# K and Q norms in a hybrid block kernel: sums of squares taken on ScalarE per head, in place of VectorE's sums over squared tiles

## The chip, the cores and the metric

The kernel runs on all 8 cores of one Trainium2 chip. Each core computes one of the 8 sequences of the batch and talks to no other core. The metric is the device time in microseconds (us) of the slowest core. Engines are named as in the profile: PE is TensorE, DVE is VectorE, ACT is ScalarE, POOL is GpSimd, SP is SyncE.

## The reference

Per sequence of 4096 positions with 1024 channels, in short:

```
h = rmsnorm(x);  z = h @ w_in          # B_c, C_c, V_c, Q, K, V_a, two gates
y_c = (B_c * causal_conv3(C_c * V_c)) @ w_conv_out
q, k: 4 heads x 2 sub-heads x 64 channels
q = rope(rmsnorm_64(q));  k = rope(rmsnorm_64(k))     # norm over each 64 channels
y_a = diff_attention(q, k, v) @ w_attn_out            # block-causal
x = x + (sig(gate_c) * y_c + sig(gate_a) * y_a) @ w_o
x = x + (silu(h2 @ Wg) * (h2 @ Wu)) @ w_down,  h2 = rmsnorm(x)
```

The norm of Q and K needs, for every position, 8 sums of 64 squares each (8 sub-heads) for Q and 8 for K. These sums are what the change is about.

## The kernel before

The sequence is worked in 8 passes of 512 positions, numbered 0 to 7. `whole_order` writes one list of steps by hand, and each engine's program walks the same list in order and does its part of each step, so every engine is a queue in this order, and semaphores join them.

A step K, V or Q (with pass j and tile 0 to 3) multiplies 128 positions by 512 columns of the weights: eight matmuls (L643) into one PSUM bank. The kernel has three such banks, `bank0` to `bank2`, and every step that opens one takes the next in turn, so **each bank is taken again three opening steps later**. A step CV is one 128-channel tile of the conv branch (matmuls at L657; in threes: c, v, b), GA is a gate, TK/TQ are transposes of a finished K or Q tile (L651), TO a transpose of attention output (L733). S are score matmuls (L708, two parts at a time), P the products with V (L725).

What happens to a K or Q tile after its matmuls:

- ACT, L770: squares the bank's 128x512 values into `scrQ`, which is two rows of the tile `scrM` (the profile calls it scrM).
- DVE, after the semaphore `zs` of that square: L981 (bank times cosine table, into `scrZ`), L984 and L986 (the two rotated halves into `rot`). The end of L986 frees the bank (semaphore `z`). Then L988 sums the squares by 64 into `ss8`, and L992 adds `rot` to `scrZ`.
- Once per four tiles (steps RK and RQ) DVE turns the 32 sums into reciprocal roots, eight small operations in `rsqrt` (L856 to L872). Steps YK and YQ (L1005) scale the rotated tile; then PE transposes it (TK, TQ) and ACT copies it to `kT` or `qT` (L778).

In the list, the K tiles of a pass alternate with V tiles (ACT copies these at L787). The Q tiles come later, with transposes and conv tiles between: TK0, Q0, YK2, TK1, CV4, Q1, YK3, TK2, CV5, Q2, CV6, TK3, Q3, CV7, CV8, RQ, and then GA0, CV9, YQ0, YQ1, GA1. From pass 1 on, the end of the attention of the pass before is spread over these steps, with its last head's steps OH (DVE L1090 to L1098, ACT squares L846), ON (DVE `rsqrt` and L1106) and TO. The conv's part on DVE is L1024, L1026, L1027, two of L1031, and L1037; its c tiles begin with ACT's copy L793.

Of the kernel before, what the change touches and what calls it, by code (L numbers as in the profile page):

```python
# [11 lines left out]
AF = mybir.ActivationFunctionType  # L12
ALU = mybir.AluOpType
AX = mybir.AxisListType
# [5 lines left out]
NST = S // T  # L20
# [370 lines left out]
def build_program():  # L391
    nc = bass.Bass("TRN2", target_bir_lowering=False, dynamic_dma_scratch_size=4096)
# [12 lines left out]
    with contextlib.ExitStack() as es:  # L405
# [4 lines left out]
        sm = {n: es.enter_context(nc.semaphore("s_" + n)) for n in SEMS}  # L410
# [28 lines left out]
        ss8 = sb("ss8", [128, 2, 3, 32], F32)  # L439
# [7 lines left out]
        scrQ = scrM[:, 1:3, :]  # L447
# [31 lines left out]
        def bank(*key):  # L479
            return banks[tb.bank[key][0]]  # L480
# [255 lines left out]
        def act_program():  # L736
            ac = Once(nc.scalar, sm)
# [9 lines left out]
            for kind, j, i in tb.order:  # L747
                key = (kind, j, i)
                if key in G:
                    done = G[key] + 1  # L750
                if kind == "NS":
# [3 lines left out]
                    else:  # L755
                        ac.wait_ge("sqx", 4 * j + i)
                    nc.scalar.activation(out=x_junk(j, i), in_=x_tile(j, i), func=AF.Square,
                                         accum_out=small[:, SM_SS + i:SM_SS + i + 1]).then_inc(sm["sqx"], 1)
# [6 lines left out]
                elif kind in ("K", "Q"):  # L765
                    n = 8 * j + i + (4 if kind == "Q" else 0)
                    ac.wait_ge("pe_d", done)
                    ac.wait_ge("rq", 12 * (n // 4) + i - 1 if i >= 2 else 12 * (n // 4 - 1) + 3 + i)
                    ac.wait_ge("bg", NFC * (j - 1))
                    nc.scalar.activation(out=scrQ[:, n % 2, :], in_=bank(*key)[:], func=AF.Square).then_inc(sm["zs"], 1)  # L770
                elif kind in ("TK", "TQ"):
                    bv = bank_bf(*key)[:, 0:512].rearrange("p (c k) -> p c k", c=4)
                    c0 = j * T + i * 128
# [26 lines left out]
                elif kind == "GA":  # L800
                    ac.wait_ge("pe_d", done)
                    if i >= 3:
                        ac.wait_ge("am", 8 * j + i - 2)
                    else:
                        ac.wait_ge("rq", 24 * min(j + 2, NST) - 8)
                        ac.wait_ge("bg", NFC * j)
                    nc.scalar.activation(out=scrM[:, i % 3, :], in_=bank(*key)[:], func=AF.Tanh, bias=hb[:, 8 + i:9 + i],  # L807
                                         scale=0.5).then_inc(sm["ta"], 1)
# [34 lines left out]
                elif kind == "OH":  # L843
                    for c in range(4):
                        ac.wait_ge("oc", 16 * (4 * j + i) + 4 + c)
                        nc.scalar.activation(out=oS[:, c, 1, 0:128], in_=oS[:, c, 0, 0:128], func=AF.Square,  # L846
                                             accum_out=nrm[:, 1, 0, 4 + c:5 + c]).then_inc(sm["osq"], 1)

        def dve_program():
            ve = Once(nc.vector, sm)  # L850

            def rsqrt(name, n0, src, scale, v, y, u, eps=None):
                yi, vi = y.bitcast(I32), v.bitcast(I32)
                inc = sm[name]
                if eps is None:
                    nc.vector.tensor_scalar(out=v, in0=src, scalar1=scale, scalar2=EPS, op0=ALU.mult, op1=ALU.add).then_inc(inc, 1)  # L856
                else:
                    nc.vector.scalar_tensor_tensor(out=v, in0=src, scalar=scale, in1=eps, op0=ALU.mult, op1=ALU.add).then_inc(inc, 1)
                ve.wait_ge(name, n0 + 1)
                nc.vector.tensor_scalar(out=yi, in0=vi, scalar1=-0.5, scalar2=float(0x5F1FFFF9), op0=ALU.mult, op1=ALU.add).then_inc(inc, 1)  # L860
                ve.wait_ge(name, n0 + 2)
                nc.vector.tensor_tensor(out=u, in0=y, in1=y, op=ALU.mult).then_inc(inc, 1)
                ve.wait_ge(name, n0 + 3)
                nc.vector.tensor_tensor(out=u, in0=u, in1=v, op=ALU.mult).then_inc(inc, 1)
                ve.wait_ge(name, n0 + 4)
                nc.vector.scalar_tensor_tensor(out=y, in0=u, scalar=-2.38924456, in1=y, op0=ALU.add, op1=ALU.mult).then_inc(inc, 1)
                ve.wait_ge(name, n0 + 5)
                nc.vector.tensor_tensor(out=u, in0=y, in1=y, op=ALU.mult).then_inc(inc, 1)
                ve.wait_ge(name, n0 + 6)
                nc.vector.scalar_tensor_tensor(out=u, in0=u, scalar=NWT_K, in1=v, op0=ALU.mult, op1=ALU.mult).then_inc(inc, 1)  # L870
                ve.wait_ge(name, n0 + 7)
                nc.vector.scalar_tensor_tensor(out=y, in0=u, scalar=1.5 * NWT_C, in1=y, op0=ALU.add, op1=ALU.mult).then_inc(inc, 1)  # L872
                ve.wait_ge(name, n0 + 8)
# [54 lines left out]
            for kind, j, i in tb.order:  # L928
                key = (kind, j, i)
# [8 lines left out]
                elif kind == "N":  # L938
                    ve.wait_ge("pe_d", done)
                    nc.vector.tensor_tensor(  # L940
                        out=h1[:, j % 2, :, i * 128:(i + 1) * 128], in0=bank_bf(*key).rearrange("p (c k) -> p c k", c=8),
                        in1=cst[:, C_GMIX:C_GMIX + 8].unsqueeze(2).to_broadcast([128, 8, 128]), op=ALU.mult).then_inc(sm["h1"], 1)
                elif kind == "TB":
# [19 lines left out]
                    for qk, c0 in ((1, C_KN), (0, C_QN)):  # L963
                        for kd in range(2):
                            g = (cst[:, c0:c0 + 64] if kd == 0 else gsw[:, qk, :]).rearrange("p (h d) -> p h d", h=2)
# [5 lines left out]
                elif kind in ("K", "Q"):  # L971
                    q = kind == "Q"
# [12 lines left out]
                                            in1=t1[:, 0:32].unsqueeze(1).to_broadcast([128, 8, 32]), op=ALU.mult).then_inc(sm["ro"], 1)  # L985
                    nc.vector.tensor_tensor(out=r3[:, :, 32:64], in0=b3[:, :, 0:32],  # L986
                                            in1=t1[:, 32:64].unsqueeze(1).to_broadcast([128, 8, 32]), op=ALU.mult).then_inc(sm["z"], 1)
                    nc.vector.tensor_reduce(out=ss8[:, q, 0, 8 * i:8 * i + 8], in_=scrQ[:, n % 2, :].rearrange("p (g d) -> p g d", g=8),  # L988
                                            axis=AX.X, op=ALU.add).then_inc(sm["rq"], 1)
                    ve.wait_ge("ro", 3 * n + 2)  # L990
                    ve.wait_ge("z", n + 1)
                    nc.vector.tensor_tensor(out=z, in0=z, in1=rot[:], op=ALU.add).then_inc(sm["ro"], 1)  # L992
                elif kind in ("RK", "RQ"):
                    q = kind == "RQ"
                    n0 = 12 * (2 * j + q)
                    ve.wait_ge("rq", n0 + 4)
                    rsqrt("rq", n0 + 4, ss8[:, q, 0, :], 1.0 / 64, ss8[:, q, 1, :], ss8[:, q, 2, :], ss8[:, q, 0, :])
                elif kind in ("YK", "YQ"):
                    q = kind == "YQ"
                    n = 8 * j + i + 4 * q  # L1000
# [183 lines left out]
```

## Time and profile before

| | before |
|---|---|
| device time, median of 3 runs (lowest to highest) | 2383.56 us (2380.15 to 2383.97) |
| the profiled execution's own time | 2384.8 us |
| its span, slowest core (core 2) | 2383.7 us |
| spans of the 8 cores | 2368.9 to 2383.7 us |
| PE busy | 2214.2 us (93%) |
| DVE busy | 1081.7 us (45%) |
| ACT busy | 1045.5 us (44%) |

The span runs from the first to the last instruction of a core. A busy PE is not PE at its peak, since matmuls are pipelined and their ends are modelled. In lists of instructions, the bracket behind a row is the idle time of the engine just before that instruction and what released it.

### The profile page before, as it was taken

The page shows a single profiled execution, that of the slowest core. Times are in us where ns is not written, and L with a number is a line of the kernel's source. Part 1 is how long each engine was busy: PE and PEld are TensorE (multiplying, and loading weights), DVE is VectorE, ACT ScalarE, POOL GpSimd, SP SyncE. Part 2 cuts the span into 40 slices and gives each one's busy share as a digit, 9 for nine tenths or more (in the row PEclk, how much of TensorE's full clock was granted, in tenths as well). Part 3 has the DMA queues.
Part 4 walks back from the last instruction along what each step waited for, and adds up shares of the span by engine and source line. Part 5 has one row for each costly group of instructions (what it writes and reads, how often), then busy time and mean ns, then how long its engine had stood idle before and what let it go on. Part 6 is the DMA issues. An engine that isn't in the chain of part 4 may idle for free.

```text
span 2383.7 us, 47963 instructions; the slowest of 8 cores (2368.9 to 2383.7 us)
## 1 busy us (share of the span) xinstructions
PE 2214.2 (93%) x17024; PEld 1155.6 (48%) x17024; DVE 1081.7 (45%) x2492; ACT 1045.5 (44%) x1761; POOL 113.1 (5%) x140
## 2 busy tenths in 40 slices
PE   4688898789998999989999999999999999999899
PEld 2243444345544555545554455554555545555344
DVE  5667353464437444464435543355433463222342
ACT  3353342334433445435544455544555546665110
POOL 1000210001000100001000000000000001000100
PEclk9799899899999999999999999999999999999999
DMA  9482999648774634635444443444434434224654
GB/s 195 115 230 44 225 191 184 206 132 221 199 208 157 195 133 139 194 122 178 131 158 147 149 155 125 151 142 154 142 116 143 150 115 146 95 81 127 214 170 149
DMA packets 120841, 371.16 MB, mean 156 GB/s; under 512 B 13344, under 2 KB 14240, under 8 KB 120480
## 3 DMA queue, kind: packets, MB, share of 16 engines
q1 hardware_dynamic: 109264, 327.70, 42.8%
q0 software_dynamic: 11344, 40.38, 11.0%
q8 instruction: 143, 2.34, 0.4%
q14 instruction: 90, 0.74, 0.1%
HBM read 341.81 MB, written 66.58 MB: 171 GB/s over the span
## 4 chain that ended last, share of the span: by engine, by line
PE 74%; DMA 9%; DVE 8%; issue 5%; ACT 3%; SPq 1%; DVEq 0%; POOL 0%; ACTq 0%; POOLq 0%
PE bank L690 25%; PE bank L657 11%; PE ob L725 10%; PE bank L697 9%; PE sc L708 6%; PE bank L643 5%; DMA out<-xr 3%; PE bank L674 3%; DMA Vs<-wblk 2%; PE bank L668 2%; PE bank L662 2%; DMA xr<-xT 2%; ACT Pb L834 1%; DMA wsc<-wS 1%; DVE scrU L1031 1%
## 5 line engine op out<-in xcount | busy, mean ns | idle before, releaser
L690 PE MATMUL bank<-h,wS 128*128 128x512 bf16 x2816 | 647.6, 380 | 3.0 <-DVE h L1066 1.6
L834 ACT ACTIVATE Pb<-sc 128x768 bf16<-128x768 f32 (+3 forms) x576 | 519.4, 949 | 246.3 <-PE sc L708 245.2
L690 PEld LDWEIGHTS bank<-h,wS 128*128 128x128 bf16 x2816 | 265.6, 98 | 283.1 <-issue 5.6
L657 PE MATMUL bank<-h,wS 128*128 128x512 bf16 x1600 | 382.8, 387 | 20.3 <-ACT kT L778 8.8
L725 PE MATMUL ob<-Vs,Pb 128*128 128x129 bf16 x4224 | 334.0, 221 | 9.7 <-ACT oS L842 9.5
L697 PE MATMUL bank<-big,wS 128*128 128x512 bf16 x1408 | 329.9, 384 | 9.2 <-DVE xr L1084 8.5
L725 PEld LDWEIGHTS ob<-Vs,Pb 128*128 128x128 bf16 x4224 | 261.6, 98 | 105.8 <-issue 20.1
L1071 DVE SCALAR_TENSOR_TENSOR scrM<-scrM,bank 128x512 f32<-128x512 f32 x176 | 120.8, 687 | 317.8 <-ACT scrM L827 317.6
L657 PEld LDWEIGHTS bank<-h,wS 128*128 128x128 bf16 x1600 | 152.1, 99 | 206.7 <-issue 47.9
L827 ACT ACTIVATE scrM<-bank 128x512 f32<-128x512 f32 x176 | 104.8, 596 | 250.9 <-PE bank L690 246.6
L697 PEld LDWEIGHTS bank<-big,wS 128*128 128x128 bf16 x1408 | 134.3, 99 | 153.6 <-issue 18.5
L708 PE MATMUL sc<-qT,kT 64*128 64x128 bf16 x4224 | 170.1, 218 | 8.9 <-ACT Pb L834 6.0
L1079 DVE TENSOR_TENSOR big<-bank,scrM 128x512 bf16<-128x512 f32 x176 | 121.7, 692 | 124.4 <-PE bank L690 117.5
L708 PEld LDWEIGHTS sc<-qT,kT 64*128 64x128 bf16 x4224 | 119.3, 94 | 121.0 <-issue 117.6
L643 PE MATMUL bank<-wS,h 128*128 128x512 bf16 x576 | 138.2, 388 | 17.7 <-DVE rot L986 9.6
L602 POOL TENSOR_TENSOR scrM<-scrM 128x512 f32<-128x512 f32 x56 | 71.0, 1268 | 1685.4 <-ACT scrM L814 1684.8
L1084 DVE SCALAR_TENSOR_TENSOR xr<-bank,xr 128x512 f32<-128x512 f32 x64 | 44.2, 691 | 208.9 <-PE bank L697 181.0
L674 PE MATMUL bank<-mixT,wS 128*128 128x512 bf16 x512 | 118.9, 381 | 6.5 <-DVE mixT L1050 2.5
L807 ACT ACTIVATE scrM<-bank,small 128x512 f32<-128x512 f32 x64 | 44.0, 687 | 138.0 <-PE bank L657 132.2
L1058 DVE SCALAR_TENSOR_TENSOR big<-bank,xr 128x512 f32<-128x512 f32 x56 | 38.7, 692 | 132.8 <-PE bank L674 86.2
L981 DVE TENSOR_TENSOR scrZ<-bank,tabs 128x512 f32<-128x512 f32 x64 | 44.2, 690 | 111.5 <-ACT scrM L770 111.2
L643 PEld LDWEIGHTS bank<-wS,h 128*128 128x128 bf16 x576 | 54.8, 100 | 80.7 <-issue 28.2
(140 smaller groups left out, 1743.9 us busy)
## 6 DMA issues: line engine op xcount, KB each, us to landing
wS<-wsc SPq DMA_DIRECT2D x400, 512.0 KB, 3.9
wS<-wblk POOLq DMA_DIRECT2D x65, 512.0 KB, 10.4
wsc<-wS SPq DMA_DIRECT2D x49, 512.0 KB, 8.8
xr<-xT SPq DMA_DIRECT2D x64, 256.0 KB, 5.1
xr<-x1s SPq DMA_DIRECT2D x64, 256.0 KB, 4.3
out<-xr SPq DMA_DIRECT2D x64, 256.0 KB, 4.5
x1s<-big SPq DMA_DIRECT2D x56, 256.0 KB, 5.4
xs<-x SPq DMA_DIRECT2D x26, 512.0 KB, 4.5
```

What stands on the lines that cost most here:

```text
L602: nc.gpsimd.tensor_tensor(out=scrM[:, 0, :], in0=scrM[:, 0, :], in1=scrM[:, 1 + i % 2, :], op=ALU.add).then_inc(sm["xa"], 1)
L643: ins = nc.tensor.matmul(bank(*key)[:], lhsT=h1[:, j % 2, k, i * 128:(i + 1) * 128], rhs=w512(b0 + k // 4, j, k % 4), start=(k == 0), stop ...
L657: ins = nc.tensor.matmul(bank(*key)[:], lhsT=w_(hf, j, o + k), rhs=h1[:, j % 2, k, :], start=(k == 0), stop=(k == 7))
L674: ins = nc.tensor.matmul(bank(*key)[:], lhsT=w_(H_WO + i // 2, j, (i % 2) * 8 + k), rhs=mixT[:, k, :], start=(k == 0), stop=(k == 7))
L690: ins = nc.tensor.matmul(bank(*key)[:], lhsT=w_(H_GU + i, j, o + k), rhs=h2[:, k, :], start=(k == 0), stop=(k == 7))
L697: ins = nc.tensor.matmul(bank("D", j, i)[:], lhsT=w_(H_DN + m // 16, turn(kind, j, i), m % 16), rhs=big[:, k, :], start=(k == 0), stop=(k ...
L708: ins = nc.tensor.matmul(sc[k % 2][:, n, m * 128:(m + 1) * 128], lhsT=kT[n * 64:(n + 1) * 64, h, kt * 128:(kt + 1) * 128], rhs=qT[n * 64:( ...
L725: ins = nc.tensor.matmul(ob[:, n * 129:(n + 1) * 129], lhsT=Pb[:, i % 4, n, m * 128:(m + 1) * 128], rhs=Vs[:, kt, h, 0:129], start=(is_fir ...
L827: nc.scalar.activation(out=scrM[:, i % 3, :], in_=bank(*key)[:], func=AF.Tanh, scale=0.5).then_inc(sm["tf"], 1)
L834: nc.scalar.activation(out=Pb[:, k % 4, :, 0:w], in_=sc[k % 2][:, :, 0:w], func=AF.Exp, scale=0.125).then_inc(sm["ex"], 1)
L1071: nc.vector.scalar_tensor_tensor(out=scrM[:, i % 3, :], in0=scrM[:, i % 3, :], scalar=1.0, in1=bank(*key)[:], op0=ALU.add, op1=ALU.mult).t ...
L1079: nc.vector.tensor_tensor(out=big[:, i, :], in0=bank(*key)[:], in1=scrM[:, i % 3, :], op=ALU.mult).then_inc(sm["bg"], 1)
```

## The change

ACT no longer squares a K or Q tile in one instruction. It squares it in eight pieces of 64 columns, each with an accumulator output that writes one column of `ss8`. DVE's sum (L988) is dropped. The semaphore `zs`, for which DVE's L981 waits, is raised behind the eighth piece. RK and RQ wait for `zs` of their fourth tile in place of the DVE sum, and the waits of ACT on the former sums go: what was read from `scrQ` is not read any more.

```
                     ac.wait_ge("pe_d", done)
-                    ac.wait_ge("rq", 12 * (n // 4) + i - 1 if i >= 2 else 12 * (n // 4 - 1) + 3 + i)
+                    ac.wait_ge("rq", 8 * (n // 4 - 1))
                     ac.wait_ge("bg", NFC * (j - 1))
-                    nc.scalar.activation(out=scrQ[:, n % 2, :], in_=bank(*key)[:], func=AF.Square).then_inc(sm["zs"], 1)
+                    for g in range(8):
+                        ins = nc.scalar.activation(out=scrQ[:, n % 2, g * 64:(g + 1) * 64], in_=bank(*key)[:, g * 64:(g + 1) * 64],
+                                                   func=AF.Square, accum_out=ss8[:, n // 4 % 2, 0, 8 * i + g:8 * i + g + 1])
+                    ins.then_inc(sm["zs"], 1)
...
                     else:
-                        ac.wait_ge("rq", 24 * min(j + 2, NST) - 8)
                         ac.wait_ge("bg", NFC * j)
...
-                    nc.vector.tensor_reduce(out=ss8[:, q, 0, 8 * i:8 * i + 8], in_=scrQ[:, n % 2, :].rearrange("p (g d) -> p g d", g=8),
-                                            axis=AX.X, op=ALU.add).then_inc(sm["rq"], 1)
                     ve.wait_ge("ro", 3 * n + 2)
                     ve.wait_ge("z", n + 1)
...
-                    n0 = 12 * (2 * j + q)
-                    ve.wait_ge("rq", n0 + 4)
-                    rsqrt("rq", n0 + 4, ss8[:, q, 0, :], 1.0 / 64, ss8[:, q, 1, :], ss8[:, q, 2, :], ss8[:, q, 0, :])
+                    n0 = 8 * (2 * j + q)
+                    ve.wait_ge("zs", n0 // 2 + 4)
+                    rsqrt("rq", n0, ss8[:, q, 0, :], 1.0 / 64, ss8[:, q, 1, :], ss8[:, q, 2, :], ss8[:, q, 0, :])
```

ACT's queue in the Q steps of a middle pass, before (L770 is the square, L793 a conv copy, L778 the copy of a transposed K tile, L842 the copy of attention output, L846 the four squares of OH):

```order
L793 COPY scrU<-bank 128x512
L778 COPY kT<-bank 128x4x128
L770 ACTIVATE scrM<-bank 128x512
L778 COPY kT<-bank 128x4x128
L842 COPY oS<-ob 128x258
L770 ACTIVATE scrM<-bank 128x512
L846 ACTIVATE oS,nrm<-oS 128x128 x4
L778 COPY kT<-bank 128x4x128
L770 ACTIVATE scrM<-bank 128x512
```

The same place with the change (the lines are numbered three or two higher):

```order
L796 COPY scrU<-bank 128x512
L781 COPY kT<-bank 128x4x128
L771 ACTIVATE scrM,ss<-bank 128x64 x8
L781 COPY kT<-bank 128x4x128
L844 COPY oS<-ob 128x258
L771 ACTIVATE scrM,ss<-bank 128x64 x8
L848 ACTIVATE oS,nrm<-oS 128x128 x4
L781 COPY kT<-bank 128x4x128
L771 ACTIVATE scrM,ss<-bank 128x64 x8
```

Nothing changes its place; each square has become eight pieces with the same neighbours. DVE's queue from Q0 to the conv tile behind it, in the same pass, before:

```order
L981 TENSOR_TENSOR scrZ<-bank,tabs 128x512
L984 TENSOR_TENSOR rot<-bank,tabs 128x8x32
L986 TENSOR_TENSOR rot<-bank,tabs 128x8x32
L988 TENSOR_REDUCE ss<-scrM 128x8
L992 TENSOR_TENSOR scrZ<-scrZ,rot 128x512
L1005 TENSOR_TENSOR yq<-scrZ,ss 128x512
L1024 TENSOR_TENSOR scrU<-bank,scrU 128x512
L1026 COPY halo<-scrU 128x2
L1027 TENSOR_SCALAR scrU<-scrU,cst_sb 128x512
L1031 SCALAR_TENSOR_TENSOR scrU<-scrU,cst_sb 128x512 x2
```

And with the change:

```order
L983 TENSOR_TENSOR scrZ<-bank,tabs 128x512
L986 TENSOR_TENSOR rot<-bank,tabs 128x8x32
L988 TENSOR_TENSOR rot<-bank,tabs 128x8x32
L992 TENSOR_TENSOR scrZ<-scrZ,rot 128x512
L1005 TENSOR_TENSOR yq<-scrZ,ss 128x512
L1024 TENSOR_TENSOR scrU<-bank,scrU 128x512
L1026 COPY halo<-scrU 128x2
L1027 TENSOR_SCALAR scrU<-scrU,cst_sb 128x512
L1031 SCALAR_TENSOR_TENSOR scrU<-scrU,cst_sb 128x512 x2
```

The sum is gone, and the add L992 now stands directly behind the product on which it depends.

## Rows read from the trace of the kernel before

**Rows 1.** The page's chain that ended last, by engine.

```profile
PE 74%; DMA 9%; DVE 8%; issue 5%; ACT 3%; SPq 1%; DVEq 0%; POOL 0%; ACTq 0%; POOLq 0%
```

**Rows 2.** Instructions by line and shape: busy us, mean ns, idle before.

```profile
L834 ACT ACTIVATE Pb<-sc 128x1024 bf16<-128x1024 f32 x400 | 394.5, 1021 | 145.8 <-PE sc L708 145.3
...
L988 DVE TENSOR_REDUCE ss<-scrM 128x8 f32<-128x512 f32 x64 | 43.3, 676 | 0.0
...
L770 ACT ACTIVATE scrM<-bank 128x512 f32<-128x512 f32 x64 | 38.1, 596 | 116.6 <-PE bank L643 116.5
L846 ACT ACTIVATE oS<-oS 128x128 f32<-128x128 f32 x128 | 38.0, 298 | 95.8 <-DVE oS L1098 95.8
...
L846 ACT ACTIVATION_READ_ACCUMULATOR oS<-oS 128x1 f32 x128 | 23.9, 187 | 0.0
```

**Rows 3.** Timeline of pass 5's OH squares: start us, us, engine, line.

```profile
1310.90 0.29 ACT L846 ACTIVATE oS<-oS 128x128 f32<-128x128 f32 x1
1311.10 0.19 ACT L846 ACTIVATION_READ_ACCUMULATOR oS<-oS 128x1 f32 x1
1311.19 0.29 ACT L846 ACTIVATE oS<-oS 128x128 f32<-128x128 f32 x1
```

**Rows 4.** Timeline of the Q steps of pass 5.

```profile
1300.20 0.60 ACT L770 ACTIVATE scrM<-bank 128x512 f32<-128x512 f32 x1 [1.20 <-PE bank L643]
...
1300.97 0.69 DVE L981 TENSOR_TENSOR scrZ<-bank,tabs 128x512 f32<-128x512 f32 x1 [3.76 <-ACT scrM L770]
...
1301.91 0.42 DVE L986 TENSOR_TENSOR rot<-bank,tabs 128x256 f32<-128x256 f32 x1
...
1302.74 1.89 PE L643 MATMUL bank<-wS,h 128*128 128x512 bf16 x8
1302.83 0.68 DVE L992 TENSOR_TENSOR scrZ<-scrZ,rot 128x512 f32<-128x512 f32 x1
...
1304.90 0.48 DVE L1027 TENSOR_SCALAR scrU<-scrU,cst_sb 128x512 f32<-128x512 f32 x1
1305.49 1.61 DVE L1031 SCALAR_TENSOR_TENSOR scrU<-scrU,cst_sb 128x512 f32<-128x512 f32 x2
1307.01 0.69 DVE L981 TENSOR_TENSOR scrZ<-bank,tabs 128x512 f32<-128x512 f32 x1
...
1308.51 1.89 PE L643 MATMUL bank<-wS,h 128*128 128x512 bf16 x8 [1.75 <-DVE rot L986]
...
1312.59 1.89 PE L657 MATMUL bank<-h,wS 128*128 128x512 bf16 x8 [2.20 <-ACT kT L778]
...
1316.76 0.38 PE L733 MATMUL bank<-ident,onq 128*128 128x128 bf16 x4 [2.06 <-DVE rot L986]
...
1319.79 0.69 DVE L981 TENSOR_TENSOR scrZ<-bank,tabs 128x512 f32<-128x512 f32 x1 [1.63 <-ACT scrM L770]
...
1325.43 0.69 DVE L1037 TENSOR_TENSOR byT<-bank,scrU 128x512 bf16<-128x512 f32 x1
...
1326.27 1.02 PE L657 MATMUL bank<-h,wS 128*128 128x512 bf16 x4 [0.49 <-DVE byT L1037]
```

**Rows 5.** Timeline of the K steps of pass 5.

```profile
1282.92 0.41 DVE L986 TENSOR_TENSOR rot<-bank,tabs 128x256 f32<-128x256 f32 x1
...
1284.19 3.62 PE L643 MATMUL bank<-wS,h 128*128 128x512 bf16 x16
```

**Rows 6.** Timeline of pass 0: PE's wait at Q0.

```profile
56.88 3.57 PE L643 MATMUL bank<-Vs,h 128*128 128x512 bf16 x8 [5.13 <-DMA Vs<-wblk]
```

**Rows 7.** PE's waits over the span: total us, times, longest.

```profile
PE bank L733 <- DVE onq L1106: 18.5, 8, 4.4
PE bank L643 <- DVE rot L986: 11.9, 9, 1.8
...
PE bank L657 <- ACT kT L778: 8.8, 4, 2.2
...
PE bank L733 <- DVE rot L986: 6.8, 4, 2.1
```

**Rows 8.** Stretches of passes 5 and 7: us, busy by engine, granted clock, DMA.

```profile
1272.00:1327.00 55.00, 48.40 (x352) 24.78 (x350) 38.78 (x94) 22.39 (x42) 0.00 (x0) 1.00 0.38 122
...
1876.00:1940.00 64.00, 58.96 (x464) 31.00 (x463) 41.80 (x103) 28.51 (x50) 0.00 (x0) 0.97 0.38 118
```

## The prediction

> **What bounds the kernel now.** I read the page first: PE is busy 93% of the span, DVE 45%, ACT 44%. So neither the 43 us of sums that DVE loses nor the work that ACT gains counts by its total; it counts where PE waits. The chain that ended last says where to look: 74% of it runs over PE, 8% over DVE, 3% over ACT [rows 1]. PE's waits then name the places: the transpose of attention output for `onq` (18.5 us), banks for the end of L986 (11.9 and 6.8 us), a bank for ACT's copy of kT (8.8 us) [rows 7]. L986 is the end of a K or Q tile's work on its bank. The timeline of the Q steps of pass 5 shows how these waits hang together [rows 4]: DVE is idle for 3.76 us until Q0's square is done, starts at 1300.97, and then works nearly without a pause until Q2's bank is free. PE waits 1.75, 2.20 and 2.06 us in that stretch, each time for something that stands in DVE's queue or behind it (the kT copy stands in ACT's queue behind OH's squares, which wait for DVE). At Q3 DVE is idle again, 1.63 us, until the square is done. **In the Q steps the path is Q0's square, then DVE, then Q3's square, then DVE.** The change lengthens the squares and shortens DVE.
>
> **The square.** One instruction of 128x512 takes 596 ns [rows 2], and L981 starts 0.17 us behind its end (1300.20 and 0.60, then 1300.97) [rows 4]. Eight pieces of 64 columns with an accumulator stand in its place. The nearest rows are OH's squares of 128 columns, which have such an output: the piece of 298 ns is followed by a read of the accumulator, 187 ns [rows 2]. They overlap: the read starts 0.20 us after its piece, and the next piece 0.09 us after the read [rows 3]. A column costs (1021 - 596) / 512 = 0.83 ns [rows 2], so a piece of 64 columns is 0.05 us shorter than one of 128: 0.15 us to its read and 0.09 us on, 0.24 us. Eight of them end 7 x 0.24 + 0.15 + 0.19 = 2.02 us after their start: **1.42 us more per tile**. I take this value, since the rows are the same instruction on the same engine. The bounds: with the reads hidden altogether, 0.15 us a piece, the extra is 7 x 0.15 + 0.34 - 0.60 = 0.79 us. With pieces that wait for each other's end, 0.22 + 0.19 = 0.41 us each, it is 2.7 us. If 64 columns pace as 128 do (0.29 us), it is 1.8 us.
>
> The Trainium skill ("ScalarE: Activation LUTs", Rules for kernel authors) speaks against cutting a tile up: it budgets about 0.3 us for each ACTIVATE and 0.83 ns per element. The 0.83 agrees with the column cost worked out above. By that rule eight pieces would be 2.8 us, an extra of 2.2 us, and the total would be an estimated 2428 us; the trace's 0.29 us for a piece with its read speaks for the lower sum.
>
> **DVE.** The sum takes 676 ns [rows 2], but does not save as much. Before, L992 starts 0.50 us after L986's end (1302.33 to 1302.83), with the sum between. Now it stands behind an instruction that it needs; such a pair starts 0.11 us apart (L1027 ends at 1305.38, L1031 starts at 1305.49) [rows 4]. **Saved: 0.39 us per tile.** If the dependent start costs nothing it is 0.50, and I see no reason for a loss.
>
> **Walk through the Q steps of pass 5** [rows 4].
> - Q0: DVE starts 1.42 us later. L986 ends at 1303.75, not 1302.33. Q1 takes this bank and starts 0.15 us after it is free (as 1308.51 stands to L986's end, 1307.01 + 1.35), so at 1303.90 in place of 1302.74: PE loses 1.16 us that it did not lose before.
> - DVE reaches Q1's L981 1.42 - 0.39 = 1.03 us later, at 1308.04. Q1's squares are 1.16 later at their start, from about 1305.95, and done at 1307.97, with 0.17 us behind them 1308.14. So L981 is 1.13 us late, and Q2's matmuls too.
> - Behind it 0.39 us are gained: OH, the kT copy, TK2's bank and Q2's squares are 0.74 us late. Q2's longer squares are covered, since DVE has YK3, CV5 and ON before Q2's L981. TO and Q3 are 0.74 us late. The loss at Q1 has been paid back in part by shorter waits.
> - Q3: DVE was idle for its square, so the 1.42 us come in full: 2.16 late, and 1.77 after the add. L1037 of CV8 frees GA1's bank, for which PE waited 0.49 us already: GA1 is 1.77 us late. From there PE goes on as before. **Pass 5 costs 1.8 us.**
>
> **The other passes.** Passes 3, 4, 6 and 7 show the same pattern in their timelines, 4 and 6 with the same three waits: five passes, 9 us. In passes 1 and 2 little attention lies between the tiles, and tile after tile releases the next; I count four squares on the path of each, 4 x (1.42 - 0.39) = 4.1, and 4.5 with what the banks add: 9 us (an estimate, by the waits in their timelines). Pass 0 has two squares on its path; what is lost in its K steps goes into the 5.13 us that PE waits for a weight there [rows 6]: 1 us. K tiles elsewhere are covered: in pass 5 K2's bank is free at 1283.33 and taken at 1284.19 + 1.73 = 1285.92 [rows 5], 2.6 us, more than 1.42. If attention work did not lie between them, this cover would be about a microsecond short. ACT's queue has room: the pieces add some 1.4 x 64 = 90 us to 1045. Exps queued behind them are late by up to 1.4 us, with 2 us and more in hand.
>
> **The clock.** In pass 5 the granted clock stays at 1.00 (2.4 GHz) in spite of three waits, in the like stretch of pass 7 it is 0.97 [rows 8], which is 0.03 x 64 = 2 us at the lower level. Longer waits may let it fall in one or two more passes. I add 3 us.
>
> **Sum.** 9 + 9 + 1 + 3 = 22 us on the profiled execution's 2384.8, 2406.8. That execution is 1.2 us above the median of the three runs (2383.56), so I forecast **2405 us**, 0.9% slower.
>
> **Rivals.**
> - *The pieces do not overlap* (2.7 us extra). Then Q1's squares are no longer covered: 2.7 at Q0, Q1 starts 2.44 late, its L981 3.7, Q2's 3.9, GA1 6.2. Five passes 31, passes 1 and 2 some 20, pass 0 3, clock 6: 2443 us. At the pace of 128 columns (1.8 us) it is 3.0 a pass and 2416 in all. For it: a bank as source, and accumulator outputs that follow each other with nothing between. Against: the 0.29 us of rows 3. Chance for above 2420: 15%.
> - *Within 0.2%, since the covers hold.* With reads hidden (0.79 us) the Q steps lose 2 x 0.79 - 3 x 0.39 = 0.4 us a pass, all in all 5 us and no clock: 2388 us. It also comes so if PE's waits for other things take up the loss, as in pass 0. 14%.
> - *Faster: DVE's relief decides.* In the Q steps the path holds two squares and three sums; the point is 2x = 3 x 0.39, x = 0.58 us, so eight pieces in under 1.2 us. At 0.9 us for eight (x = 0.3) a pass gains 0.6 us, the whole 5 us: 2378 us. For it: DVE's queue is on the path for 8% of it. Against: ACTIVATE to read alone is 0.15 us a piece. 7%.
>
> **Chances.** The forecast case, from 2391 to 2420, has 64%. What a measurement of this kernel can tell from no change is about 0.2%, 4.8 us. Slower by more: 64 + 15 = 79%, and 1 from the edge of the second rival, 80; within, 13; faster, 7. The range for 8 in 10 takes the forecast case and the nearer half of both neighbours: 2389 to 2432 us.
>
> **What would show it.** Right: 512 pieces and 512 reads, with 0.24 us from piece to piece and L983 (the former L981) some 2.2 us after the first piece; DVE's add 0.11 us behind the rotated product; in pass 5 a new wait of PE at Q1 of about 1.2 us, and GA1 1.8 us later against the pass's start; ACT busier by 90 us, DVE's busy time down by some 43. Wrong: pieces at 0.15 or 0.41 us, a Q1 without a wait, a K tile whose bank PE waits for in passes 3 to 7, or exps that hold up P or S.

## The result, and the profile after

| | before | after |
|---|---|---|
| median of four runs, us | 2381.86 | 2396.99 |
| ratio (95% interval) | | 1.0059 [1.004, 1.0079] |
| profiled execution, us | 2384.8 | 2396.92 |
| median span of the cores, us (die 0, die 1) | 2372.5, 2374.0 | 2388.7, 2388.7 |

The change makes the kernel slower by 0.6%, 14 us. The forecast was 2405 us, 21 more than before, with 2391 to 2420 as its case: the direction and the case are right, the size is half as large again as measured. In some runs a pair of cores or a whole die shows a lower granted clock than the rest and sets the time; the ratio leaves out only the worst of these, and since they were more frequent in the runs of before, the ratios of the experiments come out too low by up to 0.7%, so that I judge by the **core median**, the median span of the cores at the usual clock, of which a difference is good to 1 to 2 us.

Two lines of the page of after: busy time by engine, and the chain that ended last.

```profile
PE 2213.2 (92%) x17024; PEld 1154.6 (48%) x17024; DVE 1050.2 (44%) x2428; ACT 1120.7 (47%) x2721; POOL 113.0 (5%) x140
...
PE 74%; DVE 8%; DMA 7%; issue 5%; ACT 4%; SPq 1%; DVEq 0%; ACTq 0%; POOL 0%; POOLq 0%
```

ACT is busier by 75 us (1045.5 before; 90 predicted), DVE less by 31.5 (1081.7 before; 43 predicted). The chain is PE for 74%, as in [rows 1], and ACT's share has gone from 3 to 4%. The pieces, their reads and DVE's first product, by line and shape, against [rows 2]:

```profile
L771 ACT ACTIVATE scrM<-bank 128x64 f32<-128x64 f32 x512 | 106.5, 238 | 108.0 <-PE bank L643 107.8
...
L983 DVE TENSOR_TENSOR scrZ<-bank,tabs 128x512 f32<-128x512 f32 x64 | 44.2, 690 | 149.6 <-ACT scrM L771 149.6
...
L771 ACT ACTIVATION_READ_ACCUMULATOR scrM<-bank 128x1 f32 x512 | 104.5, 224 | 0.2
```

512 pieces and 512 reads. The means of 238 and 224 ns mustn't be added up: they overlap. DVE's idle time ahead of the first product is the plain mark of a later square: 149.6 us, 111.2 before.

The timeline of pass 5 (start us, us, engine, line, idle before and its releaser) answers to [rows 4]. Q0's square starts at 1306.91 here and at 1300.20 there, so 6.71 is to be taken off.

```profile
1306.91 0.22 ACT L771 ACTIVATE scrM<-bank 128x64 f32<-128x64 f32 x1 [1.20 <-PE bank L643]
...
1307.15 0.20 ACT L771 ACTIVATION_READ_ACCUMULATOR scrM<-bank 128x1 f32 x1
...
1307.26 0.21 ACT L771 ACTIVATE scrM<-bank 128x64 f32<-128x64 f32 x1
...
1307.46 0.22 ACT L771 ACTIVATE scrM<-bank 128x64 f32<-128x64 f32 x1
1307.56 0.20 ACT L771 ACTIVATION_READ_ACCUMULATOR scrM<-bank 128x1 f32 x1
1307.65 0.22 ACT L771 ACTIVATE scrM<-bank 128x64 f32<-128x64 f32 x1
...
1308.54 0.25 ACT L771 ACTIVATION_READ_ACCUMULATOR scrM<-bank 128x1 f32 x1
...
1308.96 0.69 DVE L983 TENSOR_TENSOR scrZ<-bank,tabs 128x512 f32<-128x512 f32 x1 [4.43 <-ACT scrM L771]
...
1309.90 0.42 DVE L988 TENSOR_TENSOR rot<-bank,tabs 128x256 f32<-128x256 f32 x1
1310.42 0.69 DVE L992 TENSOR_TENSOR scrZ<-scrZ,rot 128x512 f32<-128x512 f32 x1
1310.46 1.89 PE L643 MATMUL bank<-wS,h 128*128 128x512 bf16 x8 [0.84 <-DVE rot L988]
...
1314.61 0.68 DVE L983 TENSOR_TENSOR scrZ<-bank,tabs 128x512 f32<-128x512 f32 x1
...
1316.10 1.89 PE L643 MATMUL bank<-wS,h 128*128 128x512 bf16 x8 [1.75 <-DVE rot L988]
...
1319.79 1.89 PE L657 MATMUL bank<-h,wS 128*128 128x512 bf16 x8 [1.80 <-ACT kT L781]
...
1323.95 0.38 PE L733 MATMUL bank<-ident,onq 128*128 128x128 bf16 x4 [2.05 <-DVE rot L988]
...
1324.17 3.30 PE L643 MATMUL bank<-wS,h 128*128 128x512 bf16 x8
...
1334.75 0.69 DVE L1037 TENSOR_TENSOR byT<-bank,scrU 128x512 bf16<-128x512 f32 x1
...
1335.59 3.61 PE L657 MATMUL bank<-h,wS 128*128 128x512 bf16 x16 [0.87 <-DVE byT L1037]
```

The pieces follow each other by 0.20 us (1307.26, 1307.46, 1307.65), and each read but the first of this tile starts 0.10 us behind its piece. From the first piece to the last read's end it is 1.75 us in most tiles, x = 1.15 more than the single square. In Q0 the second piece comes 0.35 us behind the first, and the tile takes 1.88 us: so x is 1.28 there. That 0.13 us is found in Q0 of passes 3 to 7, in some K tiles and in two others, on all cores alike, and also with 32 and 128 columns; the pieces without a read (no_read, below) have it in no tile. Its cause stays open.

The new wait of PE is there, at Q1: 1310.46, 0.84 us. Against [rows 4], each step is late by:

| step | predicted | measured |
|---|---|---|
| Q0's first product (L983) | 1.42 | 1.28 |
| Q1's matmuls | 1.16 | 1.01 |
| Q1's first product (L983), Q2's matmuls | 1.13 | 0.89, 0.88 |
| the matmuls (L657) that wait for the kT copy | 0.74 | 0.49 |
| TO | 0.74 | 0.48 |
| GA1 | 1.77 | 2.61, of which 1.41 are Q3's matmuls at the lower clock (3.30 for 1.89) |

So 1.20 without the clock. Pass 6 has no slow matmul in either kernel's slowest core between Q0's square and the end of CV8's L1037. Its first and last rows, before and then after:

```profile
1597.08 0.60 ACT L770 ACTIVATE scrM<-bank 128x512 f32<-128x512 f32 x1 [1.20 <-PE bank L643]
...
1622.31 0.69 DVE L1037 TENSOR_TENSOR byT<-bank,scrU 128x512 bf16<-128x512 f32 x1
```

```profile
1605.92 0.23 ACT L771 ACTIVATE scrM<-bank 128x64 f32<-128x64 f32 x1 [1.06 <-PE bank L643]
...
1632.35 0.69 DVE L1037 TENSOR_TENSOR byT<-bank,scrU 128x512 bf16<-128x512 f32 x1
```

25.92 us before, 27.12 after. I call this stretch **the Q stretch**. Over all cores of a pass it comes out alike to 0.1 us wherever no matmul in it is slow, so it is the finest measure that this case has; the experiments use it beside the total.

PE's waits over the span (total us, times, longest), after, against [rows 7]:

```profile
PE bank L643 <- DVE rot L988: 22.5, 17, 1.8
PE bank L733 <- DVE onq L1106: 18.1, 8, 4.6
PE ob L725 <- ACT oS L844: 10.1, 10, 6.2
...
PE bank L733 <- DVE rot L988: 8.3, 4, 2.3
PE bank L657 <- ACT kT L781: 7.3, 4, 1.8
PE sc L708 <- ACT Pb L836: 6.4, 9, 1.6
...
PE bank L643 <- DVE scrU L1020: 5.8, 3, 3.0
```

The wait of L643 for a bank that DVE frees has nearly doubled (11.9 us in 9 waits to 22.5 in 17); the others of these rows have moved by 1.5 us at most, but for the last. The eight more are one at Q1 in each of passes 3 to 7 (1.30, 1.30, 0.84, 0.84, 0.39 us), and the rest in passes 0 and 1. That row, a bank of a conv tile that DVE frees late, is new at two of its three places, and the prediction had neither: it holds up Q0's matmuls by 0.6 us in pass 4, and by 3.0 in pass 0, where before PE waited 5.13 us for a weight [rows 6]. Two stretches with their granted clock (us, busy by engine, clock, DMA share, GB/s), pass 5 and pass 6 of after, answer to [rows 8]:

```profile
1280.50:1338.00 57.50, 50.05 (x345) 24.87 (x344) 35.84 (x92) 30.68 (x153) 0.00 (x0) 0.97 0.33 110
1578.00:1635.00 57.00, 49.50 (x375) 25.63 (x374) 35.46 (x89) 32.20 (x156) 0.00 (x0) 1.00 0.32 109
```

Pass 5, which was at 1.00 before, fell to 0.97. That was feared; but on the whole the opposite happened (below).

### The profile page after: what moved, and what is told of

It is laid out like the page before. It is cut to its first block, busy times and chain, and to the rows that moved or that the text cites. A ratio compares the mean times of both kernels' runs of the same rounds, so it can differ in the third digit from the quotient of the medians.

```text
span 2395.9 us, 48800 instructions; the slowest of 8 cores (2381.4 to 2395.9 us)
## 1 busy us (share of the span) xinstructions
PE 2213.2 (92%) x17024; PEld 1154.6 (48%) x17024; DVE 1050.2 (44%) x2428; ACT 1120.7 (47%) x2721; POOL 113.0 (5%) x140
## 4 chain that ended last, share of the span: by engine, by line
PE 74%; DVE 8%; DMA 7%; issue 5%; ACT 4%; SPq 1%; DVEq 0%; ACTq 0%; POOL 0%; POOLq 0%
PE bank L690 25%; PE bank L657 12%; PE ob L725 10%; PE bank L697 9%; PE sc L708 5%; PE bank L643 5%; DMA out<-xr 4%; PE bank L674 3%; PE bank L668 2%; PE bank L662 2%; DMA xr<-xT 2%; ACT scrM L771 1%; ACT Pb L836 1%; DMA wsc<-wS 1%; DVE scrU L1031 1%
## 5 line engine op out<-in xcount | busy, mean ns | idle before, releaser
L657 PE MATMUL bank<-h,wS 128*128 128x512 bf16 x1600 | 379.9, 384 | 22.1 <-ACT kT L781 7.3
L725 PE MATMUL ob<-Vs,Pb 128*128 128x129 bf16 x4224 | 333.3, 221 | 10.4 <-ACT oS L844 10.1
L657 PEld LDWEIGHTS bank<-h,wS 128*128 128x128 bf16 x1600 | 151.5, 99 | 207.5 <-issue 49.2
L643 PE MATMUL bank<-wS,h 128*128 128x512 bf16 x576 | 138.2, 388 | 24.3 <-DVE rot L988 16.8
L771 ACT ACTIVATE scrM<-bank 128x64 f32<-128x64 f32 x512 | 106.5, 238 | 108.0 <-PE bank L643 107.8
L983 DVE TENSOR_TENSOR scrZ<-bank,tabs 128x512 f32<-128x512 f32 x64 | 44.2, 690 | 149.6 <-ACT scrM L771 149.6
L771 ACT ACTIVATION_READ_ACCUMULATOR scrM<-bank 128x1 f32 x512 | 104.5, 224 | 0.2
```

The costliest lines, as they stand in the source:

```text
L643: ins = nc.tensor.matmul(bank(*key)[:], lhsT=h1[:, j % 2, k, i * 128:(i + 1) * 128], rhs=w512(b0 + k // 4, j, k % 4), start=(k == 0), stop ...
L657: ins = nc.tensor.matmul(bank(*key)[:], lhsT=w_(hf, j, o + k), rhs=h1[:, j % 2, k, :], start=(k == 0), stop=(k == 7))
L725: ins = nc.tensor.matmul(ob[:, n * 129:(n + 1) * 129], lhsT=Pb[:, i % 4, n, m * 128:(m + 1) * 128], rhs=Vs[:, kt, h, 0:129], start=(is_fir ...
L771: ins = nc.scalar.activation(out=scrQ[:, n % 2, g * 64:(g + 1) * 64], in_=bank(*key)[:, g * 64:(g + 1) * 64], func=AF.Square, accum_out=ss ...
```

## The experiments

**Theory 1** is the prediction's mechanism: what counts is by how much a square gets longer (x, us a tile) at the tiles whose square DVE waits for, less what DVE saves. **Theory 2** is whichever rival an expectation names: that ACT's load as such, DVE's relief, or the clock sets the time. Runs of before in these three batches have core medians of 2374.4, 2377.5 and 2374.4 us; each change is given against its own batch. After had 2387.1, 12.7 above the 2374.4 (the one execution of before whose cores are on record beside it has 2374.0).

**One half alone: the sum dropped, the square left whole** (no_sum). The reciprocal roots read a constant, so the normalisation of K and Q is not computed.

```
-                    for g in range(8):
-                        ins = nc.scalar.activation(... 64 columns ..., accum_out=ss8[...])
+                    ins = nc.scalar.activation(out=scrQ[:, n % 2, :], in_=bank(*key)[:], func=AF.Square)
...
-                    rsqrt("rq", n0, ss8[:, q, 0, :], ...)
+                    rsqrt("rq", n0, ssc[:, 0:32], ...)
```

> The kernel before with one square of 128x512 per tile and DVE's sum left out (the roots are taken of a constant, so Q and K are not normed). It shows DVE's relief alone. Theory 1 (the path in the Q steps runs over squares and DVE, each lost or saved tenth of a microsecond counts there): 3 x 0.39 us saved per pass in passes 3 to 7, 4 x 0.39 in passes 1 and 2, in all some 9 us faster than before, 2372 us. Theory 2 (the 14 us come from ACT's queue being busy longer, and DVE's sums lie off the path): no change, within 2 us of before.

Measured: 0.9900 [0.9875, 0.9926], core median -8.8 us. The Q stretch of passes 4 to 6 is 24.68 us, 1.24 less than before's 25.92. **DVE's relief is real, and small**: 43 us of sums are gone and 9 us of time. The three sums on the path of a Q stretch are worth 0.41 us each, not 0.68. That the total agrees with the expected 9 us is in part luck: this kernel also lost 4.9 us less than before to the lower clock (48.0 and 52.9 us, counted as in the part on the clock).

**The other half alone: pieces with accumulators, DVE's sum kept** (pieces_and_sum).

```
-                    nc.scalar.activation(out=scrQ[:, n % 2, :], in_=bank(*key)[:], func=AF.Square).then_inc(sm["zs"], 1)
+                    ac.wait_ge("zs", n)
+                    for g in range(8):
+                        ins = nc.scalar.activation(... 64 columns ..., accum_out=ssj[:, g:g + 1])
+                    ins.then_inc(sm["zs"], 1)
```

> Eight pieces with accumulators (their results unused) and DVE's sum as before. It shows the longer squares alone. With 1.16 us more per tile, theory 1: in passes 3 to 7 two squares on the path, 2.3 us each, passes 1 and 2 four squares, 5 us each, pass 0 1.7 us: some 23 us over before, 2405 us, 9 us over the changed kernel. Theory 2: as the changed kernel, 2396 us.

(The added wait is for ACT's own previous tile; it stands in every variant whose accumulators go to scratch columns, and the pieces take the same 1.75 us with it.)

Measured: 1.0077 [1.0051, 1.0104], core median +30 us, where +23 was expected. The Q stretch is 28.40 us, +2.48. So the halves add up where they can be seen: 2.48 - 1.24 = 1.24, and after has +1.20. In steps: 1.28 at Q0 and 1.15 at Q3 are 2.43, and three sums are 1.24. In the total they don't (30 - 8.8 = 21, and after has 12.7); a part of that is the clock's, as shown below.

**Twice the dose: sixteen pieces of 32 columns** (pieces16). The accumulators are not used; normalisation left out as in no_sum.

```
-                    for g in range(8):
+                    for g in range(16):
```

> The changed kernel with 16 pieces of 32 columns (accumulators into scratch columns, roots of a constant, so Q and K are not normed). If a piece with its read takes 0.2 us whatever its width, the squares end 2.8 us later than one instruction. Theory 1: then Q1 and Q2 are no longer covered, 6 to 7 us per pass in passes 3 to 7, 10 in passes 1 and 2, 5 in pass 0: 60 us over before, 2442 us. Theory 2, by ACT's added time: 14 x 2.8 / 1.16 = 34 us, 2416 us. If a piece of 32 columns is shorter (0.15 us), theory 1 gives some 35 us.

Measured: 1.0234 [1.0208, 1.026], core median +67 us. One piece follows another by 0.171 us, not by 0.10 as half the columns at a fixed price a column would give: a cut costs by the piece. A tile takes 2.96 us, x = 2.36. Twice x costs five times as much (12.7 to 67; counted from no_sum, 21.5 to 76), since the covers are used up: L643 waits for DVE 29 times in place of 17. Some of it is the clock's: this kernel loses 62.9 us to the lower level, after 45.7. PE's waits for the end of the rotated products in this kernel:

```profile
PE bank L644 <- DVE rot L991: 48.2, 29, 2.8
...
PE bank L658 <- DVE rot L991: 12.1, 10, 3.0
```

**A small dose: four pieces of 128 columns, and eight without a read** (pieces4, no_read; sums and normalisation left out).

```
-                    for g in range(8):
+                    for g in range(4):
```

> The changed kernel with four pieces of 128 columns (accumulators into scratch columns, roots of a constant, so Q and K are not normed). With 0.171 us a piece at 32 columns and 0.199 at 64, 0.144 us and 0.83 ns a column, four pieces end 1.1 to 1.15 us after the first, 0.55 us over one instruction. Theory 1, by the same slope: 1 to 2 us over before, a result within 0.2%. If OH's pace holds (0.29 us), 4 us over.

```
-                                                   func=AF.Square, accum_out=ss8[:, n // 4 % 2, 0, 8 * i + g:8 * i + g + 1])
+                                                   func=AF.Square)
```

> The changed kernel with eight pieces of 64 columns and no accumulators (roots of a constant, so Q and K are not normed). It measures what the cutting costs without the reads. A piece with its read took 0.199 us. If the read has its own slot of some 0.09 us, pieces alone follow each other in 0.10 us and end 0.9 us after the first, 0.3 us over one instruction: by theory 1 (18.5 us of the whole for each us of square, from the two points without a sum and with eight pieces) 3 us faster than before. If the read were free, as the changed kernel, 13 us slower.

pieces4: 1.0004 [0.9994, 1.0015], core median +2.0 us; Q stretch 25.94, +0.02. no_read: 1.0007 [0.999, 1.0023], core median 0.0; Q stretch 25.60, -0.32. Here is no_read's Q0 in pass 5; the eight pieces have become one row, since nothing lies between them:

```profile
1304.97 1.04 ACT L773 ACTIVATE scrM<-bank 128x64 f32<-128x64 f32 x8 [1.16 <-PE bank L644]
...
1306.18 0.69 DVE L986 TENSOR_TENSOR scrZ<-bank,tabs 128x512 f32<-128x512 f32 x1 [2.87 <-ACT scrM L773]
```

Eight pieces without a read take 1.04 us, 0.106 from one to the next; with it they take 1.75, 0.199 from one to the next. **So 0.093 us of each piece's 0.199 are the read's.** The 3 us gain that I expected of no_read did not come: it has x = 0.44, not the lower value that I reckoned with, and its Q stretch gains a third of a microsecond a pass, which passes 0 to 2 take back. The doses side by side:

| kernel (sums dropped in all) | x, us | core median | Q stretch |
|---|---|---|---|
| no_sum | 0 | -8.8 | -1.24 |
| no_read | 0.44 | 0.0 | -0.32 |
| pieces4 | 0.54 | +2.0 | +0.02 |
| after | 1.15 | +12.7 | +1.19 |
| pieces16 | 2.36 | +67 | (never free of slow matmuls) |

By the prediction's walk the Q stretch is 2x less three sums: -1.24, -0.36, -0.16, +1.06 (+1.19 with Q0's own 1.28). It holds to 0.2 us. The total breaks even at x of some 0.45 us (both small doses lie within 2 us of nothing), near to the 0.58 of the prediction's third rival.

**Which tiles pay** (only_Q03, only_Q12, only_K: pieces at these tiles alone, one square elsewhere; sums and normalisation left out in all three).

```
+                    if kind == "Q" and i in (0, 3):
                         for g in range(8):
                             ins = nc.scalar.activation(... 64 columns ..., accum_out=ssc[...])
+                    else:
+                        ins = nc.scalar.activation(out=scrQ[:, n % 2, :], in_=bank(*key)[:], func=AF.Square)
```

(`i in (1, 2)` and `kind == "K"` in the others.)

> DVE's sums left out everywhere (roots of a constant, so Q and K are not normed), eight pieces on Q0 and Q3 only, one square on the other tiles. Against the same kernel with one square everywhere (9 us, 0.4%, faster than before). Theory 1: these are the tiles for which DVE stands idle; 2 x 1.15 us in passes 3 to 7, somewhat more in passes 1 and 2, 1 to 2 in pass 0: 15 us over it, so 6 us (0.25%) slower than before, with 16 of the 64 tiles. Theory 2 (each square counts alike, 21.5 us for 64 tiles): 5 us over it, 3 to 4 us faster than before.

> The same with the eight pieces on Q1 and Q2 only. Theory 1: covered by DVE's backlog in passes 3 to 6, nearly in 7, not in 1 and 2: 4 us over the kernel with one square everywhere, 5 us (0.2%) faster than before. Theory 2: 5 us over it, 3 to 4 faster than before.

> The same with the eight pieces on the K tiles only, 32 of 64. Theory 1: their banks have time in passes 3 to 7, and count only in passes 1 and 2 (and where pass 0's loss isn't taken up by the wait for a weight): 3 us over the kernel with one square everywhere, 6 us (0.25%) faster than before. Theory 2: 11 us over it, 2 us slower than before.

| kernel | tiles | ratio | core median | against no_sum | Q stretch, pass 5 |
|---|---|---|---|---|---|
| only_Q03 | 16 | 0.9983 [0.9937, 1.0029] | +6.0 | +14.8 | 27.15 |
| only_Q12 | 16 | 0.9912 [0.9881, 0.9944] | -4.3 | +4.5 | 24.89 |
| only_K | 32 | 0.9954 [0.9916, 0.9991] | -4.1 | +4.7 | 24.67 |

The first and last rows of the Q stretch of pass 5 on a core without slow matmuls, only_Q03 (core 2) and then only_K (core 4):

```profile
1309.59 0.22 ACT L774 ACTIVATE scrM<-bank 128x64 f32<-128x64 f32 x1 [1.26 <-PE bank L644]
...
1336.05 0.69 DVE L1043 TENSOR_TENSOR byT<-bank,scrU 128x512 bf16<-128x512 f32 x1
```

```profile
1301.70 0.60 ACT L777 ACTIVATE scrM<-bank 128x512 f32<-128x512 f32 x1 [1.20 <-PE bank L644]
...
1325.67 0.69 DVE L1043 TENSOR_TENSOR byT<-bank,scrU 128x512 bf16<-128x512 f32 x1
```

**This is the clearest proof of the walk.** A quarter of the pieces, those of Q0 and Q3, carry 14.8 us; the three parts add up to 24.0, where all pieces together cost 21.5 (12.7 + 8.8). And only_Q03 has the whole Q stretch of after: 27.15 for 27.11. The pieces of Q1 and Q2 cost 0.2 us in it, those of K nothing. Most of what Q1, Q2 and K do cost lies in passes 0 to 2, where little attention covers them: from K0's square to the end of CV8's L1037, only_K takes 1.4, 1.4 and 3.2 us more than no_sum in passes 0, 1 and 2 (of the 3.2, 1.6 are longer waits for a weight's transfer), and at most 0.3 us more in passes 5 to 7. In pass 4 the K pieces aren't covered either: PE waits 0.65 us at Q0 for a conv tile's bank, where no_sum has no wait. Against the rival that each square counts alike, only_Q03 (15 or 5 us expected over no_sum) and only_K (3 or 11) decide; only_Q12 (4 or 5) can't.

**The pieces moved off DVE's path: DVE first, ACT's pieces behind it** (second_pieces; computes what after computes).

```
-        return "z", 8 * j + i + (4 if kind == "Q" else 0) + 1
+        return "zs", 8 * j + i + (4 if kind == "Q" else 0) + 1
...
                     ac.wait_ge("pe_d", done)
+                    ac.wait_ge("z", n + 1)
...
-                    ve.wait_ge("zs", n + 1)
+                    ve.wait_ge("pe_d", done)
```

The two engines still read the bank one after the other, but now the pieces free it.

> The changed kernel with the two readers of a bank in the other order: DVE's three products start at PE's end, and ACT's eight pieces come behind them and free the bank. ACT does the same work for as long, and the bank is held as long, but DVE's queue no longer waits for the squares. Theory 1: the bank waits at Q1, Q2 and TO stay, DVE's part of the path is 1.9 us earlier: 0 to 0.5 us per pass in passes 3 to 7, 2 us in passes 1 and 2: 2 to 6 us over before, 2386 us. Theory 2 (ACT's queue): as the changed kernel, 2396 us.

Measured: 1.0056 [1.0018, 1.0093], core median +15 us. **A miss**: I gave theory 1 +2 to +6 us. The rows around TO in pass 5:

```profile
1317.15 0.41 DVE L989 TENSOR_TENSOR rot<-bank,tabs 128x256 f32<-128x256 f32 x1
1317.65 0.22 ACT L772 ACTIVATE scrM<-bank 128x64 f32<-128x64 f32 x1 [4.26 <-DVE rot L989]
...
1319.65 0.58 PE L733 MATMUL bank<-ident,onq 128*128 128x128 bf16 x4 [3.89 <-ACT scrM L772]
```

And PE's waits:

```profile
PE bank L643 <- ACT scrM L772: 26.6, 18, 3.6
PE bank L733 <- ACT scrM L772: 16.3, 4, 4.3
...
PE bank L657 <- ACT scrM L772: 7.6, 2, 4.8
```

Q0's and Q3's squares are out of DVE's way, as meant. But Q2's, which ACT did while DVE was still at work on something else, must now wait for DVE to reach that tile, and PE waits 3.89 us at TO where it waited 2.06. The four waits at TO come to 16.3 us, 6.8 before. I had priced the tiles that wait for ACT and not those where ACT waits for nobody. A variant in which DVE's and ACT's reads of a bank lie side by side wasn't tried; no kernel here lets two engines read one bank at the same time.

**Pieces only where they are covered** (mixed; computes what the reference computes): Q1 in all passes but 1, Q2 in passes 0, 3 to 7: 13 tiles. Elsewhere the square and DVE's sum of before.

```
+def late_tile(kind, j, i):
+    return kind == "Q" and (i == 1 and j != 1 or i == 2 and j not in (1, 2))
...
+                    if late_tile(kind, j, i):
                         for g in range(8):
...
+                    else:
+                        ins = nc.scalar.activation(out=scrQ[:, n % 2, :], in_=bank(*key)[:], func=AF.Square)
```

> Pieces only for the Q tiles to which DVE comes late anyway (Q1 except in pass 1, Q2 except in passes 1 and 2); all other tiles as before, one square and DVE's sum. Theory 1: the longer squares are covered there, DVE gains 0.39 us on the path behind Q1 in six passes, with some more in pass 2: 2 to 5 us faster than before, 0.1 to 0.2%. Theory 2 (each square's extra time on ACT counts alike, 0.2 us of the whole per tile): 13 tiles, 3 us slower than before.

Measured: 2382.03 us against 2386.67, 0.9983 [0.9973, 0.9993], core median -1.9. The Q stretch of pass 5 is 25.46 us, -0.46. **It is the one kernel with the full computation that is faster than before**, by 0.17% (0.07 to 0.27): the sum of a tile is saved where the longer square costs nothing.

**Each tile in the order that suits it** (sorted; computes what the reference computes): DVE first for K and Q3, one square and DVE's sum for Q0, pieces first for Q1 and Q2.

```
+def dve_first(kind, i):
+    return kind == "K" or i == 3
+def single(kind, i):
+    return kind == "Q" and i == 0
```

> Each tile in the order that suits its place: K tiles and Q3 with DVE's products first and ACT's eight pieces behind them (their banks have time), Q0 as before (one square, DVE's sum), Q1 and Q2 pieces first (DVE comes late). Theory 1: 0.4 us gained behind Q1, nothing lost at Q0, DVE 1.1 us earlier at Q3 but PE bound by Q3's bank there: 0.6 us per pass in passes 3 to 7, 1 to 2 in passes 1 and 2: 5 to 7 us faster than before, and 18 to 20 faster than the changed kernel. Theory 2: 56 tiles with pieces, 11 us slower than before.

Measured: 1.0000 [0.9974, 1.0025], core median 0. **The second miss.** The Q steps did what was expected. The Q stretch of pass 5 is 24.56 us, -1.36, but that overstates it, since with DVE first at Q3 PE no longer waits for CV8's L1037. The next transposes of a Q tile (TQ0) on PE come 28.97 us behind Q0's square, 29.51 in before: 0.54 us gained, where 0.6 was expected. The K steps gave it back: in pass 5 from K0's first matmul to Q0's square it is 31.69 us, 29.84 in before. The row of PE's waits, and one such wait in pass 5 (ACT was busy with a K tile's pieces, a copy of V and two exps before it came to the copy that frees `ob`):

```profile
PE ob L737 <- ACT oS L863: 12.9, 14, 4.3
```

```profile
1283.85 0.62 ACT L808 CAST Vs<-bank 128x512 bf16<-128x512 f32 x1
...
1284.32 2.00 ACT L855 ACTIVATE Pb<-sc 128x1024 bf16<-128x1024 f32 x2
...
1286.14 0.44 ACT L863 COPY oS<-ob 128x258 f32<-128x258 f32 x1
...
1286.73 0.61 PE L737 MATMUL ob<-Vs,Pb 128*128 128x129 bf16 x8 [1.66 <-ACT oS L863]
```

In before these are 9.5 us in 10 waits, in after 10.1 in 10. ACT's queue runs in order: a square that waits for DVE holds up every exp and copy behind it.

## Why the prediction was right, and where it was off

**What bounds it: right.** Busy time didn't count (+75 us of ACT and -31.5 of DVE came to +14). The Q stretch is the path, and in it Q0's and Q3's squares: shown by only_Q03 (27.15 us, as after) against only_Q12 (24.89) and only_K (24.67).

**The square: right in kind, too large.** I gave 0.24 us a piece and x = 1.42; measured are 0.199 us and 1.15. The step from 128 to 64 columns was right (pieces4 takes 0.255 us a piece, 0.056 more, and I had taken off 0.05). What was off is the row that I started from: OH's squares pace at 0.29 us [rows 3], and pieces of the same 128 columns at 0.255. Seven steps of 0.04 us are the 0.27 us. OH's squares read SBUF and not a bank, and each of them waits for a product of DVE and raises a semaphore; the products come every 0.26 us, so they don't set the pace, and which of the other differences does no run isolates.

The Trainium skill ("ScalarE: Activation LUTs", Rules for kernel authors) budgets about 0.3 us for each ACTIVATE whose bias is a pointer operand (these squares are given no bias); by it x would be an estimated 2.2. The runs show 0.106 us a piece without a read and 0.199 with it. The Trainium skill ("ScalarE: Activation LUTs", What ACT_TABLE_LOAD costs) is closer: an ACTIVATE with immediate scale and bias takes 186 ns and 0.833 a column, 239 for 64 columns, and successive ones overlap by about 93 ns, from which I estimate 0.146 us from one to the next. The row has 238 ns, and no_read shows 0.106 us.

**DVE's relief: right.** Predicted 0.39 us a tile. The add starts 0.10 us behind the product in the rows above (1309.90 + 0.42 to 1310.42), 0.11 was predicted, and no_sum's Q stretch gives 0.41. DVE's busy time fell by 31.5 us and not by 43, as the sum's row had overlapped with its neighbours'.

**The walk: right in its path, with each step earlier by x's error.** With the measured x it gives 1.28 + 1.15 - 3 x 0.41 = 1.20; measured are 1.20 in pass 6, 1.19 in pass 5 and 1.54 in pass 4, where 1.8 was predicted. One link was not as told: I had DVE wait for Q1's longer square (1.13 us late, not 1.03), but its first product there comes 0.89 us late, which is Q0's 1.28 less the 0.39 saved, so that DVE's own queue set it and the square was covered. The wait at Q1 was predicted at about 1.2 us and is 0.84 in passes 5 and 6. No K tile waits for its bank in passes 3 to 7, but in pass 4 the K pieces make DVE late for a conv tile, and Q0's matmuls wait 0.6 us for that one's bank; this I had put at nothing. Exps hold up S for 6.4 us, as before (6.0).

**The sum.** Means over the eight cores of the profiled executions, from K0's square to the end of CV8's L1037:

| term | predicted | measured |
|---|---|---|
| passes 3 to 7 | 9 | 5.0 (where no matmul is slow: 1.2 in passes 5 and 6, 2.2 in pass 4) |
| passes 1, 2 | 9 | 10.2 (3.2 and 7.0; in the 7.0 are 2.3 of longer waits for a weight and 1.6 of clock) |
| pass 0 | 1 | 1.7 |
| between these stretches | 0 | -2.7 |
| in all | 19, and 3 for the clock | 14.2 |

**The clock: wrong in sign, and the step that failed.** I added 3 us, since longer waits might let it fall more often. Taking, for every matmul, what it took beyond the usual time of its shape, the cores of before lose 52.9 us to the lower clock and those of after 45.7 (their mean granted clocks are 0.978 and 0.980). In pass 5 of the slowest core it did fall as feared. But over passes 3 to 7 the mean loss went down by 7.4 us; in passes 0 to 2 it went up by 2.4, and between the stretches of the table down by 2.2. The other kernels scatter too: pieces_and_sum 54.4, sorted 43.9, no_sum 48.0. This is part of why the halves don't add up: in the profiled executions the mean span of pieces_and_sum is 28.9 us over before and that of no_sum 8.9 under it, 20.0 together, where after has 14.2. Of these 5.8 us the losses to the clock explain 3.8 (+1.5 and -4.9 together are -3.4, after has -7.2); the rest is open. What makes one pattern of waits better for the clock than another no run here isolates, and it stays open too.

So of the 8 us between 22 and 14, some 2 are the squares' in passes 3 to 7, 3 are the clock's that were not lost, and the rest is mostly what the clock gave back, as far as waits hadn't hidden it before. That passes 1 and 2 came near their 9 us is luck: without the longer waits for a weight and the clock they have some 6, as the same four squares with the measured x give (4 x (1.15 - 0.41) = 3.0 a pass).

**The rivals.** Pieces that don't overlap: refuted by the pace. Faster by DVE's relief: not at x = 1.15, but the break-even that this rival named (0.58) is real, at 0.45 in the totals. Within 0.2%: after lies outside (1.004 at the least), though pieces4 shows that at x = 0.54 it would have been just that.

## What to carry to other kernels

When work moves from one engine to another, don't compare the two engines' busy times: find, tile by tile, who waits for whom at that tile. Here the same edit cost 0.9 us a tile at Q0 and Q3 (14.8 us in 16 tiles), next to nothing at Q1 and Q2 of the middle passes, and the best version used it only there. And a change of order is to be priced from both sides: what the waiting engine gains, and everything that stood in the queue of the engine that now waits (both misses above are this).

## What the runs showed of the hardware

- An accumulator output costs ACT 0.093 us a piece in pace (0.199 us against 0.106 for 64 columns), though its row says 224 ns. With a read the pace is 0.171, 0.199 and 0.255 us for 32, 64 and 128 columns: about 0.144 us and 0.83 ns a column.
- Durations of overlapping ACT rows grow while their pace doesn't: within one tile from 0.22 to 0.26 us at a constant 0.2 us. Read starts, not durations.
- A stretch at the lower clock costs nothing where a wait swallows it. In pass 5 of before, three cores have no slow matmul between Q0's square and CV8's end and four have 1.9 to 2.1 us of extra matmul time; all seven take 25.9 us. There the slow matmuls lie ahead of TO's wait, which shrinks from 2.06 us to 0.36 to 0.53; in core 6:

```profile
1305.39 3.21 PE L657 MATMUL bank<-h,wS 128*128 128x512 bf16 x8 [2.20 <-ACT kT L778]
...
1309.56 0.38 PE L733 MATMUL bank<-ident,onq 128*128 128x128 bf16 x4 [0.53 <-DVE rot L986]
```

In after, three cores with 1.9 to 2.0 us of it take 28.1 to 28.5 us where the others take 27.1: there the slow matmuls are Q3's and those behind it, and TO's wait has passed. So what counts is where a slow stretch falls.
